# Prompt attention: probabilities turned by a matmul with a diagonal of reciprocal sums instead of normalised in place and transposed

### What is the reference?

```python
def mla_prompt_attend(q_lat, q_rope, c_kv, k_r):
    ...
        s = (jnp.einsum('bqhr,bkr->bhqk', qlb, c_kv)
             + jnp.einsum('bqhp,bkp->bhqk', qrb, k_r)).astype(jnp.float32)
        qpos = i * Q_BLOCK + jnp.arange(Q_BLOCK)
        s = jnp.where(kpos[None, :] <= qpos[:, None], s, -jnp.inf)
        p = jax.nn.softmax(s, axis=-1).astype(c_kv.dtype)
        return jnp.einsum('bhqk,bkr->bqhr', p, c_kv)
...
def trunk_layer(...):
    h = rmsnorm(x, norm1_g)
    q_lat, q_rope, c_kv, k_r, u, v = mixer_front(h, pos, w_in, ...)
    o_lat = attend(q_lat, q_rope, c_kv, k_r)
    a = jnp.einsum('bshr,rhv->bshv', o_lat, w_uv).reshape(B, S, MLA_WIDTH)
    g = spatial_gate(u, v, w_spatial, b_spatial)
    merged = jnp.concatenate([rmsnorm(a, out_norm_mla_g), rmsnorm(g, out_norm_gmlp_g)], axis=-1)
    x = x + merged @ w_out
    h2 = rmsnorm(x, norm2_g)
    x = x + (jax.nn.silu(h2 @ w_gate) * (h2 @ w_up)) @ w_down
```

### What was edited?

The rows of `prob` are no longer multiplied. VectorE builds, for each query tile, a 128x128 diagonal matrix of the reciprocals (`inv`), and the transpose of a tile becomes a float32 matmul of that tile, as the stationary operand, with the diagonal: the product is the turned tile, scaled. Two sets of four diagonals alternate by unit; they lie over `cmask` and `diag` and over `smask` and `qr2`, so `smask` is loaded later, behind the fetch of the fifth sample's pages, and its first use waits for it and for `uvr`. The queries are multiplied by the scale when they are moved out of PSUM, the maximum is negated by the reduction itself, and the exponential has a scale of 1; the samples' attention gets the same.

```diff
--- before.py
+++ after.py
@@ -136,10 +136,10 @@
         small = Region((nc.sbuf_base + 63) // 64 * 64)
         ident = small.put("ident", [P, P])
         ones = small.put("ones", [P, P])
-        cmask, cmaskR = small.put("cmask", [P, P]), small.put("cmaskR", [P, P], F32R)
+        cmaskR = small.put("cmaskR", [P, P], F32R)
         identR = small.put("identR", [P, P], F32R)
-        smask = small.put("smask", [P, DUOS, NS])
-        diag = small.put("diag", [P, 3, P])
+        inv0 = small.here
+        cmask, diag = small.put("cmask", [P, P]), small.put("diag", [P, 3, P])
         g1, gq, gkv = small.put("g1", [P, KD]), small.put("gq", [P, KQ]), small.put("gkv", [P, KC])
         g_mla, g_gmlp = small.put("g_mla", [P, KG]), small.put("g_gmlp", [P, KG])
         g2, gf = small.put("g2", [P, KD]), small.put("gf", [P, KD])
@@ -150,8 +150,9 @@
         sums = small.put("sums", [P, 3])
         ms, rt = small.put("ms", [P, 4, 3]), small.put("rt", [P, 4, 3])
         ve, rv, ssq = (small.put(n, [P, 4]) for n in ("ve", "rv", "ssq"))
-        mx, nmx, sm, rsm = (small.put(n, [P, 4]) for n in ("mx", "nmx", "sm", "rsm"))
-        qr2 = small.put("qr2", [P, 384])
+        nmx, sm, rsm = (small.put(n, [P, 4]) for n in ("nmx", "sm", "rsm"))
+        smask, qr2 = small.put("smask", [P, DUOS, NS]), small.put("qr2", [P, 384])
+        inv = [Region(start).put(f"inv{x}", [P, 4, P]) for x, start in enumerate((small.here - 4 * 4 * P, inv0))]
         rope0 = small.here = (small.here + 63) // 64 * 64
         cs = small.put("cs", [P, T])
         vgb = Region(rope0).put("vgb", [P, 2, GW])
@@ -301,13 +302,13 @@
         vg_ready, vg_hi, vg_free = sem("vg_ready"), sem("vg_hi"), sem("vg_free")
 
 
-        s_ready, s_mx, s_nm, s_exp, s_rc, s_pn, s_pd = (
-            sem("s_" + n) for n in ("ready", "mx", "nm", "exp", "rc", "pn", "pd"))
+        s_ready, s_nm, s_exp, s_rc, s_inv = (
+            sem("s_" + n) for n in ("ready", "nm", "exp", "rc", "inv"))
         t_ready, t_hi, t_free, pv_x, o_free = (sem(n) for n in ("t_ready", "t_hi", "t_free", "pv_x", "o_free"))
 
         q4_ready, q4_e = sem("q4_ready"), sem("q4_e")
-        s4_ready, s4_mk, s4_mx, s4_nm, s4_exp, s4_rc = (
-            sem("s4_" + n) for n in ("ready", "mk", "mx", "nm", "exp", "rc"))
+        s4_ready, s4_mk, s4_nm, s4_exp, s4_rc = (
+            sem("s4_" + n) for n in ("ready", "mk", "nm", "exp", "rc"))
         t4_ready, t4_a, t4_b, t4_new, pv4, o4_tok, o4_ready, o4, a4, a4_e = (
             sem(n) for n in ("t4_ready", "t4_a", "t4_b", "t4_new", "pv4", "o4_tok", "o4_ready", "o4", "a4", "a4_e"))
 
@@ -321,7 +322,7 @@
         n5_sq, n5_add, n5_x = sem("n5_sq"), sem("n5_add"), sem("n5_x")
 
         const_loads = [(vgb, "vgb"), (wbd, "wbd"), (bs, "bs"), (bs8, "bs8"),
-                       (gq, "gq"), (gkv, "gkv"), (cmask, "cmask"), (smask, "smask"),
+                       (gq, "gq"), (gkv, "gkv"), (cmask, "cmask"),
                        (g_mla, "g_mla"), (g_gmlp, "g_gmlp"), (g2, "g2"), (gf, "gf"), (pages, "pages")]
         CONST = 16 * len(const_loads)
 
@@ -401,6 +402,7 @@
 
             sp_.wait_ge(pv_x, tr_count(UNITS))
             fetch(4, numbers[4])
+            sp_.dma_start(smask[:, :, :], d["smask"]).then_inc(ld_uv, 16)
             sp_.dma_start(uvr[:, :, :], d["w_uvr"]).then_inc(ld_uv, 16)
             late = {b: page_numbers(b) for b in range(NB) if b not in early}
             numbers.update(late)
@@ -551,15 +553,6 @@
                         pool.tensor_tensor(qL[:, hh, c0:c0 + n], qt_[:, j % 3, 0:n],
                                            qH[:, hh, c0:c0 + n], ALU.subtract).then_inc(q_lo, 1)
 
-            def normalise(u):
-                for qi in range(3):
-                    r, qt = 4 * u + qi, 4 * (u % 2) + qi
-                    n = P * (qt + 1)
-                    row = prob[:, prob_at(qt):prob_at(qt) + n]
-                    pool.wait_ge(s_rc, r + 1)
-                    pool.tensor_tensor(row, row, rsm[:, r % 4:r % 4 + 1].broadcast_to((P, n)),
-                                       ALU.mult).then_inc(s_pn, 1)
-
             head_pieces(0)
 
 
@@ -570,13 +563,10 @@
             pool.wait_ge(kr_lo, 2)
             query_lo(0)
             head_pieces(1)
-            normalise(0)
             for u in range(UNITS):
                 p = u // 4
                 if u % 4 == 3 and u < UNITS - 1:
                     query_lo(p + 1)
-                if u < UNITS - 1:
-                    normalise(u + 1)
                 if u == 0:
                     pool.wait_ge(out_ckv, 16)
                     pool.wait_ge(n2_lo, 2 * NC)
@@ -871,13 +861,11 @@
                     if x >= 2:
                         pe.wait_ge(t_free, x - 1)
                     for qi in range(max(0, kt - 4 * blk), 4):
-                        if kt == 0 and qi < 3:
-                            pe.wait_ge(s_pn, 3 * u + qi + 1)
-                        elif kt == 0:
-                            pe.wait_ge(s_pd, u + 1)
+                        if kt == 0:
+                            pe.wait_ge(s_inv, 4 * u + qi + 1)
                         at = prob_at(4 * blk + qi) + P * kt
-                        last = nc.tensor.transpose(ps[:, 4 + x % 2, P * qi:P * qi + P], prob[:, at:at + P],
-                                                   ident[:, :])
+                        last = nc.tensor.matmul(ps[:, 4 + x % 2, P * qi:P * qi + P], prob[:, at:at + P],
+                                                inv[u % 2][:, qi, :], start=True, stop=True)
                     last.then_inc(t_ready, 1)
 
                 def product(kt):
@@ -1033,7 +1021,7 @@
             sample_product(3)
             sample_latents(3)
             pe.wait_ge(o4, KC * DUOS)
-            pe.wait_ge(ld_uv, 16)
+            pe.wait_ge(ld_uv, 32)
             for h in range(H):
                 out = ps[VH * (h % 2):VH * (h % 2) + VH, 2, NS * (h // 2):NS * (h // 2) + NS]
                 for r in range(KC):
@@ -1267,7 +1255,8 @@
                     if j >= 3:
                         act.wait_ge(q_lo, j - 2)
                         act.wait_ge(q_s, (j - 2) // NC)
-                    hi(qt_[0:NOPE, j % 3, 0:n], ps[0:NOPE, i % 4, 0:n]).then_inc(q_nope, 1)
+                    nc.scalar.activation(qt_[0:NOPE, j % 3, 0:n], ps[0:NOPE, i % 4, 0:n], ACT.Copy,
+                                         scale=SCALE).then_inc(q_nope, 1)
                 else:
                     c0 = 512 * i
                     for hh in range(2):
@@ -1301,7 +1290,7 @@
                     act.wait_ge(pv_x, tr_count(u - 1))
                 nc.scalar.activation(prob[:, prob_at(qt):prob_at(qt) + n],
                                      psf[:, 1024 * (r % 2):1024 * (r % 2) + n], ACT.Exp,
-                                     bias=nmx[:, s:s + 1], scale=SCALE,
+                                     bias=nmx[:, s:s + 1], scale=1.0,
                                      accum_out=sm[:, s:s + 1]).then_inc(s_exp, 1)
 
             def move_weighed(u):
@@ -1657,8 +1646,8 @@
                         dve.wait_ge(q_lo, j - 2)
                         dve.wait_ge(q_s, (j - 2) // NC)
                     dve.wait_ge(q_nope, j + 1)
-                    nc.vector.tensor_tensor(qt_[NOPE:P, j % 3, 0:n], ps[NOPE:P, i % 4, 0:n], cs[NOPE:P, cols],
-                                            ALU.mult).then_inc(gen_free, 1)
+                    nc.vector.scalar_tensor_tensor(qt_[NOPE:P, j % 3, 0:n], ps[NOPE:P, i % 4, 0:n], SCALE,
+                                                   cs[NOPE:P, cols], ALU.mult, ALU.mult).then_inc(gen_free, 1)
                 else:
                     c0 = 512 * i
                     for hh in range(2):
@@ -1677,28 +1666,22 @@
                                             ALU.subtract).then_inc(vg_free, 1)
 
             def invert(r):
-                s = slice(r % 4, r % 4 + 1)
+
+                u, qi = r // 4, r % 4
                 dve.wait_ge(s_exp, r + 1)
-                u, qi = r // 4, r % 4
-                if u and qi < 3:
-                    dve.wait_ge(s_pn, 3 * (u - 1) + qi + 1)
-                elif u:
-                    dve.wait_ge(s_pd, u)
-                nc.vector.reciprocal(rsm[:, s], sm[:, s]).then_inc(s_rc, 1)
-                if qi == 3:
-                    qt = 4 * (u % 2) + 3
-                    row = prob[:, prob_at(qt):prob_at(qt + 1)]
-                    dve.wait_ge(s_rc, r + 1)
-                    nc.vector.tensor_scalar(row, row, rsm[:, s], None, ALU.mult).then_inc(s_pd, 1)
+                if u >= 2:
+                    dve.wait_ge(t_ready, tr_count(u - 1))
+                nc.vector.reciprocal(rsm[:, qi:qi + 1], sm[:, qi:qi + 1]).then_inc(s_rc, 1)
+                dve.wait_ge(s_rc, r + 1)
+                nc.vector.tensor_scalar(inv[u % 2][:, qi, :], ident[:, :], rsm[:, qi:qi + 1], None,
+                                        ALU.mult).then_inc(s_inv, 1)
 
             def maximum(u, qi):
                 r, qt = 4 * u + qi, 4 * (u % 2) + qi
```

(16 more changed lines are left out.)

### What does the profiler show before the change?

The page is one execution under the profiler, slowest core; times in us unless marked ns, Lnnn a source line. Parts: engine busy times, 40 slices in busy tenths (PEclk is TensorE's granted clock), DMA queues, the critical chain, the costliest instruction groups (busy, mean ns, idle before and its releaser), DMA issues.

```text
span 1522.3 us, 21397 instructions
## 1 busy us (share of the span) xinstructions
PE 1428.2 (94%) x8380; PEld 1328.5 (87%) x8380; DVE 629.2 (41%) x1162; ACT 340.2 (22%) x688; POOL 478.9 (31%) x355
## 2 busy tenths in 40 slices
PE   6989996899999897998999999999999999999995
PEld 4758896788888656997999999999999999999994
DVE  5783126566666335116333232324241414142326
ACT  3312112565555414103101010000101010101022
POOL 1251232533422102445723132231323323233213
PEclk8989998999999899999999999999999999999997
DMA  7020010100005540410211110111101111011003
GB/s 225 1 87 15 29 32 29 39 1 18 15 2 176 182 155 5 183 42 30 83 54 46 37 55 28 55 41 41 55 28 55 39 44 55 28 55 31 24 1 118
DMA packets 33679, 85.24 MB, mean 56 GB/s; under 512 B 4210, under 2 KB 12274, under 8 KB 32914
## 3 DMA queue, kind: packets, MB, share of 16 engines
q1 hardware_dynamic: 33618, 84.42, 16.6%
HBM read 78.57 MB, written 5.84 MB: 55 GB/s over the span
## 4 chain that ended last, share of the span: by engine, by line
PE 79%; DVE 10%; issue 4%; ACT 3%; POOL 2%; DMA 1%; SPq 0%; DVEq 0%; POOLq 0%; ACTq 0%
PE ps L656 24%; PE ps L658 24%; PE ps L657 24%; PE ps L879 2%; PE ps L664 1%; PE ps L942 1%; DVE x L1475 1%; POOL h2L L632 1%; DMA x<-in_x 1%; DVE mL L1812 1%; PE ps L985 1%; DVE mx L1698 1%; DVE vf L1564 1%; POOL sq L646 0%; DVE hL L1526 0%
## 5 line engine op out<-in xcount | busy, mean ns | idle before, releaser
L1875 DVE TENSOR_TENSOR av<-st,ps 128x384 f32<-128x384 f32 (+1 forms) x66 | 35.1, 532 | 393.8 <-ACT st L1445 393.8
L656 PE MATMUL ps<-acH,dnH 128*128 128x384 f32 (+1 forms) x528 | 173.9, 329 | 4.4 <-DVE x L1887 4.4
L1887 DVE TENSOR_TENSOR x<-x,ps 128x384 f32<-128x384 f32 (+1 forms) x264 | 137.3, 530 | 92.5 <-PE ps L658 92.1
L1445 ACT ACTIVATE st<-ps 128x384 f32<-128x384 f32 (+1 forms) x66 | 31.2, 473 | 645.1 <-PE ps L658 645.1
L658 PE MATMUL ps<-acH,dnL 128*128 128x384 f32 (+1 forms) x528 | 172.3, 326 | 0.0
L656 PE MATMUL ps<-h2H,upH 128*128 128x384 f32 (+1 forms) x528 | 172.1, 326 | 0.0
L657 PE MATMUL ps<-acL,dnH 128*128 128x384 f32 (+1 forms) x528 | 172.1, 326 | 0.0
L658 PE MATMUL ps<-h2H,upL 128*128 128x384 f32 (+1 forms) x528 | 172.0, 326 | 0.0
L657 PE MATMUL ps<-h2L,upH 128*128 128x384 f32 (+1 forms) x528 | 172.0, 326 | 0.0
L656 PEld LDWEIGHTS ps<-acH,dnH 128*128 128x128 f32 x528 | 99.1, 188 | 7.8 <-DVE x L1887 7.6
L657 PEld LDWEIGHTS ps<-acL,dnH 128*128 128x128 f32 x528 | 99.1, 188 | 0.3
(11 more groups left out here) (271 smaller groups left out, 3277.5 us busy)
## 6 DMA issues: line engine op xcount, KB each, us to landing
raw<-in_w_ff SPq DMA_DIRECT2D x66, 512.0 KB, 3.3
cp<-in_cache SPq DMA_DIRECT2D x64, 272.0 KB, 4.7
x<-in_x SPq DMA_DIRECT2D x4, 1088.0 KB, 8.5
raw<-in_w_out SPq DMA_DIRECT2D x8, 512.0 KB, 5.6
raw<-in_w_in SPq DMA_DIRECT2D x6, 512.0 KB, 3.7
out_y<-x SPq DMA_DIRECT2D x4, 768.0 KB, 3.6
raw<-in_w_v SPq DMA_DIRECT2D x4, 512.0 KB, 4.5
raw<-in_w_u SPq DMA_DIRECT2D x4, 512.0 KB, 3.6
```

What stands on the lines that cost most here:

```text
L656: nc.tensor.matmul(out, wh, xh, start=start, stop=False)
L1445: nc.scalar.activation(st[:, q % 2, 0:n], ps[:, 2 * (q % 2), 0:n], ACT.Silu).then_inc(f_silu, 1)
L1875: nc.vector.tensor_tensor(a, st[:, q % 2, 0:n], ps[:, 2 * (q % 2) + 1, 0:n], ALU.mult).then_inc(f_act, 1)
L1887: nc.vector.tensor_tensor(x, x, ps[:, 4 + r % 4, 0:n], ALU.add).then_inc(y_free, 1)
```

### How fast was the old version?

| | us |
|---|---|
| median of 3 runs (lowest, highest) | 1525.62 (1523.53, 1526.07) |
| the profiled execution's own time | 1523.99 |
| its span in the trace | 1522.3 |
| TensorE matmul busy | 1428.2 (94%) |
| TensorE weight load busy | 1328.5 (87%) |
| VectorE busy | 629.2 (41%) |
| GpSimd busy | 478.9 (31%) |
| ScalarE busy | 340.2 (22%) |

### Faster or slower?

Slower: a run takes 1.2% more time than it did.

| | before | after |
|---|---|---|
| median of 4 runs, us (lowest, highest) | 1524.83 (1523.53, 1526.07) | 1543.02 (1541.04, 1545.85) |
| span of the profiled execution, us | 1522.3 | 1539.1 |
| from the first turn to the samples' first scores (prompt part), us | 291.2 to 524.2: 233.0 | 291.5 to 541.3: 249.8 |
| from there to the output projection (samples' part), us | 524.2 to 591.3: 67.1 | 541.3 to 608.2: 66.9 |

The ratio of the times is 1.0121, 95% interval 1.0099 to 1.0142: slower, by 18.2 us or 1.2%. Of the 16.8 us between the spans, the prompt part holds all.

The account below looks back on a forecast made before the run. TensorE was taken to bound prompt attention; +32 + 1.5 - 9 + 2.5 = +27 us, less some idle that absorbs turns, about +24, gave 1549 us, range 1538 to 1558.

Parts of the forecast that it names:

- The price of a turn: Prompt attention on TensorE: a plain float32 matmul costs 0.22 us, twice a transpose, +32 us over 288 turns.
- What is given back: Prompt attention: shorter chains and longer TensorE work remove waits and lowered clock, -9 us in the sum.
- waits on VectorE's and GpSimd's products ahead of turns: Ahead of prompt turns: of 7.4 + 1.0 us waiting for these engines, about 6 us should go.
- waits on exponentials and the clock: Prompt attention: waits for exponentials and lowered clock behind stalls should shrink by 3 us more.
- idle time that takes up turns: TensorE: some idle time absorbs turns, bringing the sum from +27 to about +24 us.
- The mask: Start of the samples' attention: mask loads late, landing near 536 for use at 530.72; half hidden, +2.5 us.
- Turns at reduced clock: Turns of unit 15, run at reduced clock, add 1 to 2 us, +1.5 in the sum.

### Why was the prediction right, and which of its terms were mis-sized?

**The outcome and its main cause.** The change made the kernel slower by 18.2 us (1524.83 to 1543.02 us), as was forecast (1549 us, +24). The cause is the second TensorE record of every turn: a transpose of a 128x128 float32 tile is one record of 0.11 us, a plain float32 matmul of the same tile is two, and TensorE is the engine that bounds this part. With the plain matmul put into the kernel before alone, with the identity and all else as it was, the kernel took 1543.73 us against 1524.17; with every transpose of the kernel before simply issued twice it took 1543.08 us. With transposes by the identity put back into the changed kernel, which leaves out the division by the sums, it took 1519.13 us.

**The price of a turn: right.** The prediction put a turn by a plain matmul at 0.22 us, twice a transpose, +32 us in all. It was read from the spreading of norm factors, where 54 matmuls are 108 records. The changed kernel has 576 records in the turns for 288 tiles, still 0.11 us apart, which is 288 x 0.112 = 32 us. Some 4 us of it may belong to the longer weight load of the plain matmul (median 0.192 us against 0.141) and not to the number of records: groups of eight plain matmul records hold TensorE for 0.86 us, groups of eight doubled transposes for 0.81. The count of records decides the sign: the durations of one record (0.273 us for the transpose, 0.275 for the plain matmul, both medians) look the same, and whoever compares these forecasts no change on TensorE and a gain. The Trainium skill, "FP8 and Floating Point Precision", section "TensorE Precision Notes", says that true FP32 takes four passes through the array. No run here shows the number of passes. The trace has two records for a plain float32 matmul, and 0.22 us for its 128 columns, where an fp32r product of 128 columns takes 0.11 us from start to start and one of 512 columns 0.23 us: twice as long for the same columns, and nearly four times as long for each column if the wide product is the measure. "Perfetto Trace Analysis" of the Trainium skill, section "Transposes", advises that logical transposes be issued as transposes and not as standard matmuls. The runs agree: 1524 against 1544 us in the kernel before, 1519 against 1543 us in the changed one.

**What is given back: mis-sized.** The prediction took about 9 us off, 6 for waits on VectorE's and GpSimd's products ahead of turns and 3 for waits on exponentials and the clock, and some 3 more for idle time that takes up turns. The traces show 16 in the prompt part (from the first turn to the samples' first scores): idle time of TensorE fell from 17.6 to 8.1 us (-9.5) and time lost to a lowered clock from 13.65 to 6.83 us (-6.8). The split was off as much as the sum. Of the waits on VectorE's and GpSimd's products, 8.4 us, 3.7 went and not 6; the other waits gave 5.8 us and the clock 6.8, where 3, or 6 with the idle time, had been taken for both. With plain matmuls alone 11.5 of the 16 us came back, with the shorter chains alone (transposes kept) 4.9. In detail:

- Small waits filled by TensorE's own longer work, 6.3 us. With plain matmuls alone the waits ahead of score products, most of them for exponentials, fell from 4.0 to 0.6 us, on the low parts from 2.3 to 0.4, on GpSimd from 1.0 to nothing. The prediction counted only part of these. TensorE, with more work between two waits, arrived later at each and found ready what it waits for.
- The four long waits ahead of a unit's first turn, 7.4 to 4.7 us. They are a chain that starts at TensorE's last score matmul, so longer work elsewhere leaves them alone (7.3 us with plain matmuls alone). The shorter chain cuts them: it takes 2.17 us instead of 2.82, by the row multiply of 0.75 us that became 0.28 and the separate negation of 0.15 us that went. With transposes kept, each wait then is 1.53 us; with the plain matmuls, which keep TensorE at work longer inside the chain, 1.17.
- The clock. Before, each of these four waits was followed by a dip of some 3.4 us at half clock, 6.8 us lost in that profile; after, none. In eight profiles of six kernels waits of 1.7 to 2.0 us were followed by a dip in 12 of 20 cases and waits of up to 1.53 us in 0 of 12. Two things go with fewer dips: the shorter wait (with transposes kept, 10 of 12 cases at the long wait and 0 of 4 at 1.53 us) and the plain matmul (at the long wait, 2 of 8 cases). With plain matmuls alone, both profiles lost 8.53 us to a lowered clock in the whole part, against 13.65 and 15.36 us before. Which of the two the changed kernel owes its steady clock to is not shown; these are counts over few profiles. The prediction had this inside its 3 us.

The halves tried alone nearly add up: +19.6 us for the matmuls and -5.0 us for the chains, 14.6 against 18.2 measured. In the profiles the prompt part fits better: +20.5 and -4.5 us, 16.0 against 16.8. The changed kernel's runs spread over 4.8 us, so the difference is not explained further.

**The mask: right in kind, too large.** +2.5 us was taken for the sample mask queued behind the fifth sample's pages. The wait ahead of the samples' first transposes is 1.42 us; with the mask loaded ahead of those pages the samples' part fell from 66.9 to 65.4 us. The weights on the same semaphore landed 5.0 us after their issue, not 6.7, but they were issued later, so that the first use of the mask came 4.7 us later than with the mask ahead. TensorE lost 1.42 of these; other work hid two thirds, where the prediction had let it hide half. In the time of the samples' part nothing of it shows (67.1 us before, 66.9 after), as the profile of the kernel before has a dip there, worth about 1.5 us, and that of the changed kernel none.

**Turns at reduced clock: right in size.** 1 to 2 us were taken. Of the last unit's turns 12 tiles ran mostly at half clock after the change, 16 records in 3.78 us and 8 in 1.73, one per 0.21 us, so their second records cost about 1.2 us more (12 x 0.10). In the sum of the two traces this is a part of the 6.83 us lost to a lowered clock.

### What carries over to other kernels?

Before an operation of TensorE is exchanged for another, count how many records one call makes, in a place of the same kernel that already uses it; durations of single records hide the difference, because they overlap. Scaling folded into a transpose is paid for on TensorE, here +20 to +24 us, and when TensorE bounds the stretch, the elementwise engine that had time to spare (GpSimd, 31% busy) is the better place. A long wait costs more than its length where the clock falls behind it: when the change cut four waits from about 1.8 to 1.2 us and put plain matmuls around them, four dips with a loss of 6.8 us went too.

### What was not expected of the hardware?

The granted clock fell to half in only some of the profiles behind the same wait: the kernel before showed four dips in one profile and three in another, the one with plain matmuls none and two, at unchanged waits (1.82 and 1.83 us). And its losses behind the last unit's score rows, where small matmuls of the samples' queries follow a wait of 2 us, differed between 5 and 10 us from profile to profile of kernels that do the same there (6.8 and 10.2 us in the two profiles of the kernel before). Ahead of the prompt part, five profiles of kernels with the same instructions up to there lost 15.4 to 24.8 us to a lowered clock, and the first turn came between 287.3 and 294.6 us. One profile is not enough to put a few microseconds of clock down to a change.
